# Convolution taps in the attention stage: products on ScalarE, additions on GpSimd, fewer taps on VectorE

**Profiler page.** One profiled execution on the slowest core, in us unless ns is written; L12 is line 12 of the kernel. 1 busy time (PEld: TensorE's weight loads), 2 busy tenths in 40 slices (PEclk: granted clock), 3 DMA queues, 4 the chain that ended last, 5 costly groups with the idle time before them and its releaser, 6 DMA issues.

```text
span 2865.0 us, 37275 instructions
## 1 busy us (share of the span) xinstructions
PE 2764.1 (96%) x13414; PEld 2244.4 (78%) x13414; DVE 1749.5 (61%) x1974; ACT 787.7 (27%) x1297; POOL 1734.5 (61%) x984
## 2 busy tenths in 40 slices
PE   8899999999899999999998999999999998999999
PEld 6678888888787888877776778888777776788887
DVE  6885756427868666256777567063567776832635
ACT  3433322102443222025555222021223331300202
POOL 5784666665966666654453547666564444666663
PEclk9999999999999999999999999999999999999999
DMA  4202233332112233322221223332231211233331
GB/s 149 67 31 65 90 101 96 103 104 85 34 45 89 96 98 99 103 89 74 67 74 45 81 74 110 96 95 96 81 102 60 66 60 54 88 101 97 95 96 59
DMA packets 66484, 237.45 MB, mean 83 GB/s; under 512 B 7264, under 2 KB 7520, under 8 KB 66336
## 3 DMA queue, kind: packets, MB, share of 16 engines
q1 hardware_dynamic: 65504, 234.00, 25.5%
q10 hardware_dynamic: 832, 1.51, 0.2%
HBM read 233.38 MB, written 2.10 MB: 82 GB/s over the span
## 4 chain that ended last, share of the span: by engine, by line
PE 82%; DVE 9%; DVEq 3%; issue 3%; ACT 1%; POOL 0%; ACTq 0%; DMA 0%; SPq 0%; POOLq 0%
PE ps L475 24%; PE ps L478 24%; PE ps L481 24%; PE ps L1146 1%; DVE qw L2499 1%; DVE ps L1796 1%; PE ps L638 1%; PE ps L1006 1%; PE ps L998 1%; PE ps L1001 1%; PE ps L1182 1%; PE ps L879 0%; DVE negmax L1908 0%; PE ps L958 0%; DVE qf L1897 0%
## 5 line engine op out<-in xcount | busy, mean ns | idle before, releaser
L410 POOL TENSOR_SCALAR w_hi<-w_raw 128x1024 fp32r<-128x1024 f32 x437 | 482.7, 1105 | 1076.2 <-PE ps L475 989.9
L412 POOL TENSOR_TENSOR w_lo<-w_raw,w_hi 128x1024 fp32r<-128x1024 f32 x437 | 1101.9, 2522 | 36.5
L475 PE MATMUL ps<-x_hi,w_hi 128*128 128x512 f32 x1864 | 745.3, 400 | 25.7 <-DVE x_lo L1668 5.5
L481 PE MATMUL ps<-x_hi,w_lo 128*128 128x512 f32 x1864 | 730.6, 392 | 0.0
L478 PE MATMUL ps<-x_lo,w_hi 128*128 128x512 f32 x1864 | 730.4, 392 | 0.0
L475 PEld LDWEIGHTS ps<-x_hi,w_hi 128*128 128x128 f32 x1864 | 352.6, 189 | 112.2 <-issue 12.3
L478 PEld LDWEIGHTS ps<-x_lo,w_hi 128*128 128x128 f32 x1864 | 353.0, 189 | 75.1 <-issue 4.3
L481 PEld LDWEIGHTS ps<-x_hi,w_lo 128*128 128x128 f32 x1864 | 352.4, 189 | 74.7
L475 PE MATMUL ps<-a_hi,w_hi 128*128 128x512 f32 x512 | 200.1, 391 | 0.0
L478 PE MATMUL ps<-a_lo,w_hi 128*128 128x512 f32 x512 | 199.3, 389 | 0.0
L481 PE MATMUL ps<-a_hi,w_lo 128*128 128x512 f32 x512 | 199.3, 389 | 0.0
(11 more groups left out here) (422 smaller groups left out, 4618.3 us busy)
## 6 DMA issues: line engine op xcount, KB each, us to landing
w_raw<-wts SPq DMA_DIRECT2D x437, 512.0 KB, 3.4
xres<-xT SPq DMA_DIRECT2D x2, 1024.0 KB, 8.3
outT<-xres SPq DMA_DIRECT2D x8, 256.0 KB, 2.1
pf<-pT ACTq DMA_DIRECT2D x2, 512.0 KB, 3.7
prm<-prm SPq DMA_DIRECT2D x1, 452.0 KB, 4.1
lev<-levels ACTq DMA_DIRECT2D x1, 384.0 KB, 3.9
wtmp<-pos SPq DMA_DIRECT2D x1, 128.0 KB, 2.8
ident<-identity SPq DMA_DIRECT2D x1, 64.0 KB, 10.0
```

The lines of the kernel that those rows point to most:

```text
L410: nc.gpsimd.tensor_scalar(w_hi[:, s, :], w_raw[:, s, :], 1.0, 0.0, ALU.mult, ALU.add).then_inc(w_rounded[s], 1)
L412: nc.gpsimd.tensor_tensor(w_lo[:, s, :], w_raw[:, s, :], w_hi[:, s, :].bitcast(F32), ALU.subtract).then_inc(w_split[s], 1)
L475: mm = nc.tensor.matmul(out, whi, xhi, start=first, stop=False)
L481: return nc.tensor.matmul(out, wlo, xhi, start=False, stop=last)
```

**Timings so far.**

- time of the profiled execution: 2866.84 us
- its span: 2865.0 us
- granted TensorE clock, mean: 0.987
- TensorE matmuls busy: 2764.1 us (96%)
- VectorE busy: 1749.5 us (61%)
- GpSimd busy: 1734.5 us (61%)
- ScalarE busy: 787.7 us (27%)
- split of one weight block on GpSimd, L410 and L412, mean: 1105 + 2522 ns
- convolution copies (L428) and additions (L433) on GpSimd, median: 1564 and 1284 ns, 52 each

**Task.**

```python
c_q = _rmsnorm(p[..., :o1], g_q[l])
q = (c_q @ w_uq[l]).reshape(b, s, MLA_HEADS, MLA_NOPE_DIM + MLA_ROPE_DIM)
kv = (c_kv @ w_ukv[l]).reshape(b, s, MLA_HEADS, MLA_NOPE_DIM + MLA_V_DIM)
y_attn = _mla_attention(q_nope, q_rope, k_nope, k_rope, v)
a, gt = jnp.split(p[..., o3:], 2, axis=-1)
u = a * jax.nn.sigmoid(gt)
u = _dwconv(u, w_dw_conv[l], b_dw_conv[l])      # 31 taps, 512 channels
u = jax.nn.silu(_layernorm(u, g_conv_ln[l], b_conv_ln[l]))
y = jnp.concatenate([y_attn, u], axis=-1) @ w_o[l]
```

**Modification.** ScalarE makes the scaled copies of all 31 taps of channel tile 2 and of the first 11 taps of tile 3 (`tap_products`), into three buffers instead of two; GpSimd only adds them, 40 additions a layer. VectorE takes tiles 0 and 1 and the last 20 taps of tile 3. The steps are placed anew in the three engines' programs, on GpSimd after blocks 15 to 17 and 19 to 22.

```diff
--- before.py
+++ after.py
@@ -85,9 +85,11 @@
 VW = VDIM + 1
 K_BANK = [2, 3, 1, 5]
 POOL_CH = 2
-CONV_BY_DVE = [0, 1, 3]
-POOL_K = 27
-POOL_TAPS = {16: 3, 17: 4, 19: 20}
+CONV_BY_DVE = [0, 1]
+SHARED_CH, SHARED_K = 3, 11
+POOL_TAPS = {15: 2, 16: 3, 17: 4, 19: 12, 20: 7, 21: 6, 22: 6}
+N_ADDS = CONV_K - 1 + SHARED_K - 1
+assert sum(POOL_TAPS.values()) == N_ADDS
 
 W_IN, W_KV, W_UQ, W_O, W_UP, W_DN = 14, 2, 4, 8, 2 * FT, 24
 IN_STEPS = ([(0, 0), (0, 1), (0, 2), (1, 0), (1, 1), (0, 3), (1, 2), (1, 3)]
@@ -219,7 +221,7 @@
         kv_hi, _ = at("kv_hi", [P, KKV, S], F32R)
         kv_lo, _ = at("kv_lo", [P, KKV, S], F32R)
         mrow, _ = at("mrow", [P, 2, S], F32R, o_uhi)
-        ptmp, _ = at("ptmp", [P, 2, S], F32, o_uhi + 10240)
+        ptmp, _ = at("ptmp", [P, 3, S], F32, o_uhi + 10240)
         q_hi, o_qhi = at("q_hi", [P, 2, S], F32R)
         q_lo, _ = at("q_lo", [P, 2, S], F32R)
         a_sb, _ = at("a_sb", [P, S], F32, o_qhi)
@@ -336,7 +338,7 @@
         sc_ready, exp_done, pv_done, o_read = sem("sc_ready"), sem("exp_done"), sem("pv_done"), sem("o_read")
         ot_done, o_round, o_split = sem("ot_done"), sem("o_round"), sem("o_split")
         tap = sem("tap")
-        u1_ready, ptap, pconv_done = sem("u1_ready"), sem("ptap"), sem("pconv_done")
+        u1_ready, ptap, tap_made = sem("u1_ready"), sem("ptap"), sem("tap_made")
         yc_ready, ln_ready, raw_passed, u_round, u_split = (sem("yc_ready"), sem("ln_ready"),
                                                                  sem("raw_passed"), sem("u_round"), sem("u_split"))
         xn_ready, y0_ready, side, yg_ready, sgz_ready = (sem("xn_ready"), sem("y0_ready"), sem("side"), sem("yg_ready"),
@@ -414,34 +416,14 @@
 
             def conv_steps(l):
 
-                c, pc, done = POOL_CH, l * LPC + PL, l * (2 * POOL_K - 2)
-                y1 = yconv[:, c, :]
-
-                def scaled(k):
-                    w = prm[:, pc + L_CW + c * CONV_K + k, :]
-                    if k == 0:
-                        pool.wait_ge(u1_ready, l + 1)
-                        ins = nc.gpsimd.tensor_scalar(y1, upad[:, c, k:k + S], w, prm[:, pc + L_CB + c, :], ALU.mult, ALU.add)
-                    else:
-                        if k >= 3:
-                            pool.wait_ge(ptap, done + 2 * k - 2)
-                        ins = nc.gpsimd.tensor_scalar(ptmp[:, k % 2, :], upad[:, c, k:k + S], w, None, ALU.mult)
-                    ins.then_inc(ptap, 1)
-
-                def added(k):
-                    pool.wait_ge(ptap, done + 2 * k)
-                    nc.gpsimd.tensor_tensor(y1, y1, ptmp[:, k % 2, :],
-                                            ALU.add).then_inc(ptap if k < POOL_K - 1 else pconv_done, 1)
-
-                scaled(0)
-                scaled(1)
-                yield
-                for k in range(2, POOL_K):
-                    scaled(k)
-                    added(k - 1)
+                for a in range(N_ADDS):
+                    shared = a >= CONV_K - 1
+                    y1 = yconv[:, SHARED_CH if shared else POOL_CH, :]
+                    pool.wait_ge(tap_made, l * (N_ADDS + 2) + a + (3 if shared else 2))
+                    if a and a != CONV_K - 1:
+                        pool.wait_ge(ptap, l * N_ADDS + a)
+                    nc.gpsimd.tensor_tensor(y1, y1, ptmp[:, a % 3, :], ALU.add).then_inc(ptap, 1)
                     yield
-                added(POOL_K - 1)
-                yield
 
             for l in range(DEPTH):
                 steps = conv_steps(l)
@@ -1308,15 +1290,41 @@
                                                    scale=ident[0:TT, qt:qt + 1])
                     ins.then_inc(shift_ready, 1)
 
+                def tap_products(l):
+
+                    a = 0
+                    for c, count in ((POOL_CH, CONV_K), (SHARED_CH, SHARED_K)):
+                        for k in range(count):
+                            w = prm[:, pc + (L_CW + c * CONV_K + k), :]
+                            if k == 0:
+                                act.wait_ge(u1_ready, l * 2 + (1 if c == POOL_CH else 2))
+                                ins = nc.scalar.activation(yconv[:, c, :], upad[:, c, k:k + S], ACT.Identity,
+                                                           bias=prm[:, pc + (L_CB + c), :], scale=w)
+                            else:
+                                if a >= 3:
+                                    act.wait_ge(ptap, l * N_ADDS + (a - 2))
+                                ins = nc.scalar.activation(ptmp[:, a % 3, :], upad[:, c, k:k + S], ACT.Copy, scale=w)
+                                a += 1
+                            ins.then_inc(tap_made, 1)
+                            yield
+
+                taps = tap_products(l)
+
+                def make_taps(n):
+                    for _ in range(n):
+                        next(taps, None)
+
                 def conv_square(c):
                     act.wait_ge(yc_ready, l * CT + (c + 1))
                     square(c, lq + (KKV + KQ + c), yconv[:, c, :])
 
                 table(ACT.Exp)
+                make_taps(3)
                 query_round(0)
                 values(0)
                 for tt in range(1, TT):
                     values(tt)
+                make_taps(2)
                 shift(0)
                 query_round(1)
                 for h in range(HEADS):
@@ -1329,6 +1337,7 @@
                             p = h // 2 - 1
                             act.wait_ge(ot_done, l * 4 + (p + 1))
                             nc.scalar.activation(k_hi[:, 2 * p, :], ps[0][:, :], ACT.Copy).then_inc(o_round, 1)
+                        make_taps(2 if kt == 1 or kt == 3 and h < 2 else 1)
                     if h + 1 < HEADS:
                         shift(h + 1)
                     if h + 2 < HEADS:
@@ -1763,7 +1772,7 @@
 
                 nstep = [0]
                 PER = CONV_K + 1
-                STEPS = PER * len(CONV_BY_DVE) + CONV_K - POOL_K
+                STEPS = PER * len(CONV_BY_DVE) + CONV_K - SHARED_K
 
                 def conv(n):
 
@@ -1774,8 +1783,8 @@
                         done = l * STEPS + nstep[0]
                         if i == len(CONV_BY_DVE):
                             dve.wait_ge(tap, done)
-                            a, u = ps[6][:, :], upad[:, POOL_CH, POOL_K + k:POOL_K + k + S]
-                            w = prm[:, pc + (L_CW + POOL_CH * CONV_K + POOL_K + k), :]
+                            a, u = ps[6][:, :], upad[:, SHARED_CH, SHARED_K + k:SHARED_K + k + S]
+                            w = prm[:, pc + (L_CW + SHARED_CH * CONV_K + SHARED_K + k), :]
                             if k == 0:
                                 ins = V.tensor_scalar(a, u, w, None, ALU.mult)
                             else:
@@ -1804,7 +1813,7 @@
                 def gated(c):
                     dve.wait_ge(sig_ready, l * CT + (c + 1))
                     V.tensor_tensor(upad[:, c, CPAD:CPAD + S], a_sb[:, :], sg_sb[:, :], ALU.mult)
-                    if c == POOL_CH:
+                    if c in (POOL_CH, SHARED_CH):
                         dve.drain().then_inc(u1_ready, 1)
                     else:
                         dve.drain()
@@ -1927,13 +1936,11 @@
                 query(0)
                 for h in range(5, HEADS):
                     key_low(h)
-                conv(2)
                 query_split(0)
                 for qt in range(TT):
                     row_max(0, qt)
+                query(1)
                 conv(1)
-                query(1)
-                conv(2)
                 query_split(1)
                 for h in range(HEADS - 1):
                     for qt in range(TT):
@@ -1949,15 +1956,16 @@
                             o_lo_part(h // 2 - 1)
                         if h == HEADS - 2 and qt == 2:
                             dve.drain()
-                            V.tensor_tensor(ssum[:, :], ssum[:, :], yconv[:, 3, :], ALU.add)
+                            dve.wait_ge(ptap, l * N_ADDS + CONV_K - 1)
+                            V.tensor_tensor(ssum[:, :], ssum[:, :], yconv[:, POOL_CH, :], ALU.add)
                     conv(3)
                     if h:
                         o_part(h - 1)
                     if h == HEADS - 2:
-                        dve.wait_ge(pconv_done, l + 1)
-                        V.tensor_tensor(yconv[:, POOL_CH, :], ps[6][:, :], yconv[:, POOL_CH, :], ALU.add)
+                        dve.wait_ge(ptap, (l + 1) * N_ADDS)
+                        V.tensor_tensor(yconv[:, SHARED_CH, :], ps[6][:, :], yconv[:, SHARED_CH, :], ALU.add)
                         dve.drain()
-                        V.tensor_tensor(ssum[:, :], ssum[:, :], yconv[:, POOL_CH, :], ALU.add).then_inc(sum_ready, 1)
+                        V.tensor_tensor(ssum[:, :], ssum[:, :], yconv[:, SHARED_CH, :], ALU.add).then_inc(sum_ready, 1)
                     if h + 2 < HEADS:
                         query(h + 2)
                         conv(2)
```

**Estimate beforehand.** The prediction took GpSimd's program order as what counts, with TensorE waiting in order behind it. Per layer 10 - 2 + 3 - 1 - 2 = 8 us, two layers 16 us: 2880 us, 2868 to 2893 in 8 of 10 cases.

**Effect.** Change in run time: +1.2%.

The changed kernel took 2899.87 us (median of 4 runs, 2896.31 to 2902.83) against 2863.3 us (median of 4 runs of the kernel before); the ratio is 1.012, with a 95% interval of 1.0108 to 1.0133. The medians differ by 36.6 us; the ratio gives 34 us, between 31 and 38. That is outside the predicted range of 2868 to 2893 us.

What follows compares the result with a forecast made beforehand.

Steps and rivals of the forecast that it cites:

- Block 16 ready near 125 us, TensorE 11 us late: On GpSimd, two additions waiting for ScalarE's copies precede block 16, split near 125 us; TensorE's query products start 11 us late.
- The estimate of 0.6 us for a copy: On ScalarE, behind the key roundings and Exp table load: 0.6 us a copy, second and third existing at 118.6 and 119.2 us.
- Net cost of that start: At each layer's first query: first score product from 119.47 to about 129.8 us, 10 us late; VectorE perhaps regains 2 us.
- put the clock at nothing: TensorE's granted clock: the 0.76 behind the 200 to 210 us gap may go, one like it follows the new gap; no net.
- a refund at the stage's end: Behind the gap at 200 to 210 us, the granted clock of 0.76 may go, offsetting a like one after the new gap.
- Blocks 18 and 19 split in a row, 3 us a layer: GpSimd splits both back to back, 7 us; ScalarE's three buffers need an addition first and its exponentials queue: about 3 us.
- Gains of VectorE's relief, 1 us in the heads and 2 us at the end: VectorE saves 12 us a layer; credited 1 us in late heads, TensorE nearly full, and 2 us for the 200–210 us gap.

**Why the prediction was right in direction and wrong in size.**

The kernel got slower for the reason forecast, by 36.6 us instead of 16. The main cause is GpSimd's program order: two additions placed before weight block 16, the first query weights, wait for ScalarE's copies, so the block is ready at 125 us instead of 104 and TensorE stands 11.4 us for it in each of two layers. Moving those two additions behind the blocks, with every copy and tap kept, brought 24.0 of the 36.6 us back. The second cause is a pair of splits in a row, which keeps ScalarE from its buffers and its exponentials and row maxima behind them; taking the pair apart alone brought 8.8 us, and both moves together 34.4 us, to 2865.44 us against 2866.83.

Point by point:

- **Block 16 ready near 125 us, TensorE 11 us late.** Right: 124.95 and 11.39 us. The estimate of 0.6 us for a copy was close: two copies took 1.32 us. The Trainium skill, "PSUM — Partial Sum Buffer", section "Engine vs sequencer instructions", says that the queues of ScalarE, VectorE and GpSimd are strictly first in, first out and that matmuls complete in program order. This case's trace agrees: GpSimd idled 19.28 us in front of the two additions and the split behind them, though the block's data had been loaded (the DMA engines moved nothing from 110 to 120 us), and TensorE ran no matmul at all for 11.39 us.
- **Net cost of that start: first score product 10 us late, 2 us given back by VectorE, 8 us a layer.** This is the step that failed most: it was 12 to 13. The first score product came at 132.23 us, 12.8 late and not 10. The first query's evacuation was 11.9 us late, and that of the fourth query 13.2 (in layer two, 28.5 less the 16 us brought along from layer one, 12.5). Two things were missing. First, the clock: it was granted 0.50 in the 10 us around the gap's end, and the nine passes of the first query took 129.01 - 125.00 = 4.0 us, where they took 115.59 - 113.55 = 2.0 before. The prediction had put the clock at nothing, the price here set off against a refund at the stage's end, which was had in layer one alone. Second, what VectorE gave back (the second query was 10.5 us late, 1.4 less than the first) was lost again at once, since block 17, the next query weights, too stood behind additions that wait for copies, and TensorE waited another 2.39 us for it: the third query was 12.8 us late.
- **Blocks 18 and 19 split in a row, 3 us a layer.** The mechanism was right, the size half: the delay grew by 6.1 us between the fourth and fifth query in layer one and by 6.8 in layer two; taking the pair apart returned 4.4 us a layer, and 5.2 (2875.91 - 2865.44, halved) where block 16 was already cured. The prediction named the two splits, 7 us, and the three buffers, and put about 3 us without a sum. But after the splits ScalarE needs four more additions, one for each copy in its queue before the row maxima. TensorE got no work for 4.83 us and started again at the lower clock (0.71 granted in the 10 us from 160 us).
- **Gains of VectorE's relief, 1 us in the heads and 2 us at the end.** Right in size as a sum, measured alone: leaving the 16 steps out of the kernel before made it 6 us faster, 3 a layer, not the 24 us that 16 steps of 0.75 us in two layers would be. The Trainium skill, "Perfetto Trace Analysis", section "Optimizing Scalar/DVE Operations", says that work may be moved to ScalarE if VectorE is saturated. Here VectorE was busy 80.7 of the 90 us from 120 to 210, but TensorE 80.0 of the same 90. Both engines were nearly full, and emptying one of them uncovered only 3 us. Where it fell was not as forecast: in that run's trace layer one gained 1.4 us up to the eighth query and 4.8 us at the stage's end, where the clock stayed at full instead of 0.76, and layer two 3.8 us between the first and the eighth query and nothing at the end. In the changed kernel the end of layer one's stage gained 20.4 - 15.9 = 4.5 us, that of layer two nothing: in the kernel before the clock had been granted at 0.76 behind the gap of layer one and in full at the same place in layer two.

With what was measured in the traces of both layers, the sum is 13 + 6.5 - 2 = 17.5 us a layer, 35 in all, where 16 had been forecast. The sum is read off the two traces, whose spans differ by 35.0 us, and so proves nothing by itself; it shows where the forecast missed, per layer: 5 us at the start, 3.5 at the pair of splits, 1 in the gains. The range was too narrow above: the two losses were each underrated, and both for leaving out what follows a gap, the slower clock and the queue that has to be worked off first.

**What to carry to other kernels.**

Before giving an in-order engine a wait on another engine, look for what stands behind that wait in its queue: here two additions of 1.3 us held back a 3.5 us weight split that TensorE needed, and the wait cost nothing once the split came first. When two engines pass work through a few buffers, compare the longest other job between two hand-overs (here 7 us of splits) with what the buffers cover, and count how many hand-overs must follow before the urgent work in the same queue comes up. The worth of relieving a busy engine can be measured first, by leaving the work out; here that was 6 us, and everything paid for it has to fit below.

**What the runs showed of the hardware.**

- A gap on TensorE can cost more than its length. After 11.4 us without a matmul the passes started every 0.43 us instead of every 0.23, for about 5 us; after 4.83 us likewise, for about 4 us; and after 2.69 us, with both moves made, for about 3.5 us. It need not: the kernel before has a gap of 2.65 us in layer one, ending at 110.69 us, with passes every 0.23 us behind it, and the same gap of 2.66 us at the same place of layer two, ending at 725.93 us, with passes every 0.43 us from 727.1 to 730.1 us.
- Taps of VectorE that follow each other on one accumulator were slower in a row than taps that alternate between two: in the changed kernel four in a row took 3.44 us on the shared tile's single bank (at 190.69 us) and 2.72 us on the two banks of tiles 0 and 1 (at 159.52 us), with 0.75 us for a single tap in both. The change moves 16 more taps a layer to the single bank; what that costs the whole was not measured.
